# A decoder step on eight cores: the sample row of four gate chunks moved from TensorE to VectorE, and B's up-projection requested earlier

## The chip, the cores and the metric

The kernel runs on the eight cores of one Trainium2 chip, the same program on each. Core c computes the prompt tokens 128c to 128c + 127 and the one new token of sample sequence c; no core sends anything to another. The metric is the device time of the slowest core in microseconds.

## The reference, cut to what matters

One layer of a decoder runs for a prompt of 1024 tokens and for eight sample sequences of one new token each, with the same weights. All numbers are float32, D = 1024, four heads of 128 in either branch.

```python
h = rms(x, w_norm)
aq, ak, av, az, bq, bk, bv, bz, bb, ba, ga, gb = split(h @ w_in)   # 4x512, 4x512, 4, 4, 1024, 1024
...
o_a = rms(diff_attend(rope(rms(aq)), keys, values, lam), a_subln) * (1 - lam_init) * silu(az)
o_b = rms(gated_delta(bq, bk, bv, beta, g), b_onorm) * silu(bz)
y = sigmoid(ga) * (o_a @ w_up_a) + sigmoid(gb) * (o_b @ w_up_b)
out = x + y @ w_out
```

Branch A is causal differential attention: two softmaxes over 64 features each per head, the second subtracted with a weight lam. For the sample token its keys and values come from a paged cache of 4096 tokens. Branch B is a gated DeltaNet, for the prompt in chunks and for the sample as one step of its state. Both results are gated, projected up, mixed by the merge gates ga and gb and projected out. The sample token needs every column of h @ w_in, so each weight that is loaded for the prompt is also multiplied with the sample's column.

## The kernel before, in words

**Weights.** w_in is cut into twelve chunks of 512 columns, in the order BK, AQ, BQ, BV, AV, AK, AZ, BZ, GA0, GA1, GB0, GB1, and each chunk into eight units k of 128 rows: a unit is a tile of 128 x 512. The last six chunks (AZ and BZ, the branch gates; GA0 to GB1, the merge gates) are needed for the core's own 128 tokens and its sample token alone. They are loaded in 24 pairs of units, 512 KB each, into a ring of eleven slots (`pair_buffer`): slots 0 to 2 lie in wraw, slots 3 to 10 in wmem, which the scan's key projection uses until then.

**The own tokens' product.** `own_units` (L1820) multiplies xown with the units of a chunk, one matmul of 128 x 512 for each unit into bank n % 2 (L1827). After every fourth unit it runs four `sample_unit`s (L1483): each has four matmuls, one per 128 columns, whose stationary operand is one column of the sample's x (L1493), at four column positions of the array, into row 32g of bank 7. A chunk's eight sample units accumulate there. `sample_row` on ScalarE (L647) copies the row out, scaled. A sample unit raises `raw_used`, and this is what SP waits for before it loads the next pair into the same slot.

**The scan.** The keys of eight token tiles are projected while the DeltaNet scan runs over eight chunks (the loop at L1857). In each step t TensorE runs scan_r, scan_w (L1789) and scan_s (L1796), each behind a VectorE operation, with a key tile between them; the values of the sample's cache are multiplied in, too, two pages at a time, gathered on GpSimd's queue into a ring of two. In the last step the units of AZ stand in the place of a key tile: units 0 to 5 (pairs 0 to 2) ahead of scan_w, units 6 and 7 (pair 3) right behind it.

**The heads.** Behind the scan, for each head h of branch A, TensorE's order is: own_chunk(BZ + h), the scores of head h + 1 (L1907), the transposes of the softmax weights of head h (`weights_T`, L1929), their product with the values (`attend`, L1940), and a little of the sample's DeltaNet step. Beside it VectorE adds the mask (L1346) and takes the maxima (L1347) of a head, ScalarE takes two exponentials (L884), and VectorE combines the two softmaxes (L1356). The transposes of head h wait for this combination; the scores of head h + 1 overwrite the banks that the exponentials of head h read. `attend(h)` waits until ScalarE has copied out the sample row of chunk BZ + h, as both use bank 7. Then come the last chunk GB1, the transposes of both branches' outputs, the up-projections (L2002) and the sample's (L2011), and the output projection (L2023).

**What sets the order.** Every engine's instructions are written out by hand and run in that order; semaphores are counted. All loads but the gathers stand in one program on SP. From the scan on it reads: pairs 0 to 2; mask; stores of the sample's values and keys; pairs 3 to 10, when the last key tile is done with wmem (`kt_ready`); store of the keys (read back by ScalarE's first exponential as `kout_st`); the sample's state and its convolution rows; store of the state; then B's up-projection in four pieces, each followed by two pairs; A's up-projection in four pieces, each followed by a pair; the output projection. B's up-projection lies in the memory of LT, of which scan_w of step t reads the t-th eighth.

Of the kernel before, what the change touches and what calls it, by code (L numbers as in the profile page):

```python
# [33 lines left out]
KD = D // P  # L34
# [60 lines left out]
def _program(nc, a, ctx):  # L95
# [28 lines left out]
    def once(name):  # L124

        return next((s[group], names.index(name) + 1) for group, names in ONCE.items() if name in names)
# [132 lines left out]
    wout = big[:, 0:KD * D].rearrange("p (k n) -> p k n", k=KD)  # L259
    wupa = xmem[:, 1, :, 0:W].rearrange("p (k c) n -> p k c n", k=AH)  # L260
    wupb = LT.rearrange("p c h n -> p (c h n)").rearrange("p (k c n) -> p k c n", k=AH, c=2)
    pb0, pbx = kwork[:, 0:SEQ], kwork[:, SEQ:2 * SEQ]
    amask, PT = prod[:], pages[:, 0]
    late = [xmem[:, 0, k, 0:W] for k in range(KD)]
# [18 lines left out]
    def h3(ap):  # L283
        return ap.rearrange("p (h n) -> p h n", h=AH)
# [4 lines left out]
    def hbank(b):  # L289
        return h3(ps[:, b, :])  # L290
# [110 lines left out]
    def _(sp):  # L401
        def load(dst, src, name):
            sp.dma_start(dst, src).then_inc(s[name], 16)
# [17 lines left out]
        def store(dst, src):  # L421
            load(dst, src, "out_st")
            outs.append(dst)
# [22 lines left out]
        def own_pairs(i0, i1):  # L446

            for i in range(i0, i1):
                n, k = divmod(2 * i, KD)
                if i < RAW_PAIRS:  # L450
                    sp.wait_ge(s["raw_used"], AK * KD + KD - WRING + 2 * i + 2)
                    weights_split(sp, AK, KD - WRING + 2 * i + 1)
                elif i < OWN_PAIRS:
                    sp.wait_ge(s["kt_ready"], NT)
                else:
                    sp.wait_ge(s["raw_used"], AZ * KD + 2 * (i - OWN_PAIRS) + 2)
                load(pair_buffer(i), a["w_chunks"][AZ + n, :, k:k + 2, :], f"own_in{i % OWN_PAIRS}")

        own_pairs(0, RAW_PAIRS)
# [5 lines left out]
        store(a["out_vs"], srow[ROWS, AV, :])  # L465
        sp.wait_ge(*once("sk_done"))
        store(a["out_ks"], srow[ROWS, AK, :])
        own_pairs(RAW_PAIRS, OWN_PAIRS)
        sp.wait_ge(s["krot_done"], NT)
        load(a["out_k"], ksrc[OWN % 2], "kout_st")  # L470
# [8 lines left out]
        store(a["out_ssm"], S)  # L479
        sp.wait_ge(*once("go_ready"))  # L480
        pairs = iter(range(OWN_PAIRS, (NCHUNK - AZ) * KD // 2))
        for k in range(AH):
            load(wupb[:, k], a["w_up_b"][:, k], "wupb_in")
            for i in (next(pairs), next(pairs)):
                own_pairs(i, i + 1)
        for k in range(AH):
            load(wupa[:, k], a["w_up_a"][:, k], "wupa_in")
            i = next(pairs)
# [14 lines left out]
        for c, n in enumerate((BQ, BK, BV)):  # L503
            store(a["out_convs"][2, c], srow[ROWS, n, :])
        sp.wait_ge(s["own_ready"], NCHUNK - AZ)
        load(x_own, a["x_own"], "xo_in")
        sp.wait_ge(*once("xs_clear"))
        load(xs[ROWS], a["x_smp"].rearrange("o (c g d) -> (o g) c d", c=2, g=AH), "xs_in")
# [135 lines left out]
    def _(act):  # L644
        link = Link(act, s["a_"])

        def sample_row(n):  # L647

            act.wait_ge(s["raw_used"], (n + 1) * KD)
            nc.scalar.activation(sample_row_of(n), ps[:, 7, 0:HD], ACT.Copy, scale=rsB).then_inc(s["s_evac"], 1)  # L650

        def weights_hi(n, k0, k1):
# [248 lines left out]
        for h in range(AH):  # L901
# [10 lines left out]
            if h == 1:  # L912
# [3 lines left out]
                for c in range(2):  # L916
                    ins = nc.scalar.activation(sT[:, c, :], ps[:, 6, c * HD:(c + 1) * HD], ACT.Copy)
                ins.then_inc(once("sT_ready")[0], 1)
        sample_row(GB1)
        own_gate(GB1)  # L920

        act.wait_ge(s["oT_mm"], 1)
# [2 lines left out]
        nc.scalar.activation(soT, ps[:, 6, 0:2 * HD].rearrange("p (c n) -> p c n", c=2), ACT.Copy).then_inc(once("soT_ready")[0], 1)  # L925
        act.wait_ge(s["oT_mm"], 2)
        nc.scalar.activation(oaT, hbank(5), ACT.Copy).then_inc(s["oT_done"], 1)
        act.wait_ge(s["s_evac"], NCHUNK)
        nc.scalar.activation(sgt, srow_late[:, GA0 - AZ:], ACT.Tanh, scale=0.5).then_inc(once("sgt_ready")[0], 1)
        for i in range(2):  # L930
# [7 lines left out]
    def _(dve):  # L938
# [419 lines left out]
        def silu_z(i):  # L1358

            dve.wait_ge(s["own_evac"], i + 1)  # L1360
            V.scalar_tensor_tensor(late[i], late[i], 1.0, bank(i % 2), ALU.add, ALU.mult).then_inc(s["z_ready"], 1)

        sy3 = sy.rearrange("p (c d) -> p c d", c=3)
        sth3 = sth.rearrange("p (c d) -> p c d", c=3)
        su_row = sth[:, HD:2 * HD]
# [65 lines left out]
        silu_z(1)  # L1431
        combine(1)
        sample_qkv()
        maxes(2)
        combine(2)
        dve.wait_ge(s["zw_ready"], 2)
        V.tensor_tensor(ob, ob, h3(z_b), ALU.mult).then_inc(once("ob_done")[0], 1)
        maxes(3)
        sample_step()
        combine(3)  # L1440
        sample_branches()
        dve.wait_ge(s["o_evac"], AH)
        V.tensor_scalar(osq, osq, 1.0 / HD, EPS, ALU.mult, ALU.add).then_inc(once("o_mean")[0], 1)
# [2 lines left out]
        dve.wait_ge(*once("ors_ready"))  # L1446
        link(V.tensor_tensor(oa, oa, bc(ors, P), ALU.mult))
        V.scalar_tensor_tensor(oa, oa, rstd7, h3(z_a), ALU.mult, ALU.mult).then_inc(once("oa_done")[0], 1)

# [24 lines left out]
    def _(pe):  # L1476
# [6 lines left out]
        def sample_unit(n, k):  # L1483

            if k == 0:
                if n:
                    pe.wait_ge(s["s_evac"], n)

                if n > BZ:
                    pe.wait_ge(s["o_evac"], n - BZ)  # L1490
            weights_landed(pe, n, k)
            for g in range(AH):
                ins = T.matmul(ps[32 * g:32 * g + 1, 7, 0:HD], xcol[:, k:k + 1], raw(n, k)[:, g * HD:(g + 1) * HD],  # L1493
                               start=(k == 0), stop=(k == KD - 1), tile_position=(0, 32 * g))
            ins.then_inc(s["raw_used"], 1)

        def split_product(dst, left, right, first, last, **more):

# [321 lines left out]
        def own_units(n, k0, k1):  # L1820

            if n == AZ and k0 == 0:
                pe.wait_ge(*once("xown_ready"))
                pe.wait_ge(s["k_evac"], OWN)
            for k in range(k0, k1):
                weights_landed(pe, n, k)
                ins = T.matmul(bank(n % 2), xown[:, k, :], raw(n, k), start=(k == 0), stop=(k == KD - 1))  # L1827
                if k == KD - 1:
                    ins.then_inc(s["own_ready"], 1)
                if k % 4 == 3:  # L1830
                    for u in range(k - 3, k + 1):
                        sample_unit(n, u)

# [122 lines left out]
        for h in range(AH):  # L1956
            own_chunk(BZ + h)
            if h + 1 < AH:
                score(h + 1)
            weights_T(h, 0)  # L1960
            weights_T(h, 1)
            attend(h)
            if h == 0:

                T.matmul(ps[:, 6, 0:HD], combm[:], srow[:, AQ, :], start=True, stop=True).then_inc(once("sa_mm")[0], 1)
            if h == 1:

                pe.wait_ge(*once("sy_done"))
                for c in range(2):
                    ins = T.transpose(ps[:, 6, c * HD:(c + 1) * HD], sy[:, c * HD:(c + 1) * HD], ident)  # L1970
                ins.then_inc(once("sT_mm")[0], 1)
            if h == 2:

                pe.wait_ge(*once("sT_ready"))
                pe.wait_ge(s["s0_in"], 16)
                for c in range(2):
                    for g in range(AH):
                        ins = T.matmul(ps[32 * g:32 * g + 1, 6, c * HD:(c + 1) * HD], sT[:, 1 - c, 32 * g:32 * g + 1], S0[:, g, :],
                                       start=True, stop=True, tile_position=(0, 32 * g))
                ins.then_inc(once("kS_ready")[0], 1)  # L1980
# [17 lines left out]
        for m, (src, w) in enumerate(((obT, wupb), (oaT, wupa))):  # L1998
            pe.wait_ge(s["oT_done"], m + 1)
            for i in range(2):  # L2000
                for k in range(AH):
                    ins = T.matmul(bank((2, 0)[m] + i), src[:, k, :], w[:, k, i, :], start=(k == 0), stop=(k == AH - 1))  # L2002
                if m:
                    ins.then_inc(s["up_ready"], 1)

        pe.wait_ge(*once("soT_ready"))
        for i, w in enumerate((wupa, wupb)):
            for c in range(2):
# [132 lines left out]
```

## Time and profile before

| | |
|---|---|
| time, median of 3 runs | 483.13 us (478.16 to 483.14) |
| profiled execution | 481.64 us |
| its span on the slowest core (7) | 480.1 us |
| spans of the eight cores | 473.2 to 480.1 us |
| TensorE busy | 441.3 us, 92% of the span |
| VectorE busy | 297.4 us, 62% |
| ScalarE busy | 158.1 us, 33% |
| GpSimd busy | 151.3 us, 32% |
| DMA, mean over the span | 126 GB/s |

The span runs from the first to the last instruction of the core; the execution's own time has in it what lies around the span. In the profile PE is TensorE's matmuls, PEld its loads of the stationary operand, DVE VectorE, ACT ScalarE, POOL GpSimd and SP the engine that issues the loads. Busy shares are taken over the whole span, which has stages of different kinds: the feature projections and the convolution up to about 180 us, the inverse of the chunk systems up to 275, the scan up to 368, the heads up to 438, the projections to the end. One matmul of 128 x 512 in float32 shows as two records.

### The profile page before, as it was taken

The page shows a single profiled execution, that of the slowest core. Times are in us where ns is not written, and L with a number is a line of the kernel's source. Part 1 is how long each engine was busy: PE and PEld are TensorE (multiplying, and loading weights), DVE is VectorE, ACT ScalarE, POOL GpSimd, SP SyncE. Part 2 cuts the span into 40 slices and gives each one's busy share as a digit, 9 for nine tenths or more (in the row PEclk, how much of TensorE's full clock was granted, in tenths as well). Part 3 has the DMA queues.
Part 4 walks back from the last instruction along what each step waited for, and adds up shares of the span by engine and source line. Part 5 has one row for each costly group of instructions (what it writes and reads, how often), then busy time and mean ns, then how long its engine had stood idle before and what let it go on. Part 6 is the DMA issues. An engine that isn't in the chain of part 4 may idle for free.

```text
span 480.1 us, 9863 instructions; the slowest of 8 cores (473.2 to 480.1 us)
## 1 busy us (share of the span) xinstructions
PE 441.3 (92%) x3627; PEld 311.8 (65%) x3627; DVE 297.4 (62%) x551; ACT 158.1 (33%) x317; POOL 151.3 (32%) x112
## 2 busy tenths in 40 slices
PE   0999989969899996997999989999998999999997
PEld 0777765647788874886487867888865455554553
DVE  2893077741879999888698476555564776740310
ACT  3860044335652243442144422222213333422010
POOL 0000100066568679765465124444230110010000
PEclk9988899988999999999999999999999999999999
DMA  7972002776012324343216304444267999931001
GB/s 176 279 203 70 24 23 44 193 188 193 13 18 61 131 89 128 97 148 98 100 48 166 114 11 127 138 132 132 89 154 286 240 261 270 365 143 47 0 9 39
DMA packets 26399, 60.56 MB, mean 126 GB/s; under 512 B 7272, under 2 KB 7664, under 8 KB 26352
## 3 DMA queue, kind: packets, MB, share of 16 engines
q1 hardware_dynamic: 21744, 43.15, 31.2%
q0 software_dynamic: 4608, 16.78, 11.0%
q8 instruction: 30, 0.49, 0.5%
q14 instruction: 17, 0.14, 0.1%
HBM read 57.78 MB, written 2.14 MB: 125 GB/s over the span
## 4 chain that ended last, share of the span: by engine, by line
PE 69%; DVE 18%; issue 6%; ACT 3%; DMA 3%; DVEq 1%; POOL 0%; SPq 0%; ACTq 0%; POOLq 0%
PE ps L1500 23%; PE ps L1827 9%; PE ps L1493 5%; DVE big L959 4%; PE ps L2023 3%; PE ps L2002 3%; DVE kwork L1167 2%; DVE sc L1118 2%; DVE ps L1166 2%; PE ps L1526 2%; PE ps L1809 2%; PE ps L1656 2%; PE ps L1641 2%; PE ps L1940 2%; PE ps L1907 2%
## 5 line engine op out<-in xcount | busy, mean ns | idle before, releaser
L523 POOL TENSOR_TENSOR sm<-sm,half 128x8 f32<-128x8 f32 (+3 forms) x18 | 24.1, 1341 | 170.1 <-DVE sm L977 67.6
L1500 PE MATMUL ps<-xhi,whi 128*128 128x512 f32 x128 | 55.0, 430 | 7.4 <-DVE wlo L392 7.4
L1500 PE MATMUL ps<-whi,xhi 128*128 128x512 f32 x128 | 54.9, 429 | 3.8 <-POOL wlo L392 3.8
L1500 PE MATMUL ps<-xhi,wlo 128*128 128x512 f32 x128 | 52.4, 410 | 0.0
L1500 PE MATMUL ps<-xlo,whi 128*128 128x512 f32 x128 | 52.3, 409 | 0.0
L1500 PE MATMUL ps<-wlo,xhi 128*128 128x512 f32 x128 | 50.3, 393 | 0.7 <-issue 0.7
L1500 PE MATMUL ps<-whi,xlo 128*128 128x512 f32 x128 | 50.1, 391 | 0.0
L392 POOL TENSOR_TENSOR wlo<-wraw,whi 128x512 fp32r<-128x512 f32 x24 | 38.0, 1613 | 13.4 <-ACT whi L660 13.4
L959 DVE SCALAR_TENSOR_TENSOR big<-vmem,cst,big 128x1024 f32<-128x1024 f32 x24 | 39.0, 1627 | 2.5 <-ACT utail L683 0.6
L1500 PEld LDWEIGHTS ps<-xhi,whi 128*128 128x128 f32 x128 | 25.7, 201 | 14.3 <-issue 9.6
L1500 PEld LDWEIGHTS ps<-whi,xhi 128*128 128x128 f32 x128 | 24.0, 187 | 14.2 <-issue 10.3
L1827 PE MATMUL ps<-wmem,xmem 128*128 128x512 f32 x64 | 29.6, 602 | 0.0
L1500 PEld LDWEIGHTS ps<-xlo,whi 128*128 128x128 f32 x128 | 25.6, 200 | 5.9
L1500 PEld LDWEIGHTS ps<-xhi,wlo 128*128 128x128 f32 x128 | 25.8, 201 | 4.6
L1500 PEld LDWEIGHTS ps<-wlo,xhi 128*128 128x128 f32 x128 | 24.0, 188 | 5.6
L536 POOL DMA_INDIRECT pages<-in_cache_v,ridx x16 | 16.2, 1014 | 35.6 <-PE ps L1809 24.3
L1500 PEld LDWEIGHTS ps<-whi,xlo 128*128 128x128 f32 x128 | 24.1, 189 | 3.5
L1493 PE MATMUL ps<-wraw,xcol 128*1 128x128 f32 x512 | 22.2, 275 | 3.9 <-DMA wraw<-in_w_chunks 3.0
L1493 PEld LDWEIGHTS ps<-wraw,xcol 128*1 128x1 f32 x512 | 9.1, 82 | 21.4 <-issue 20.0
L557 POOL TENSOR_TENSOR prod<-pages,qB 128x1024 f32<-128x1024 f32 x8 | 20.2, 2525 | 8.5 <-DVE sc L1118 5.0
L1827 PEld LDWEIGHTS ps<-wmem,xmem 128*128 128x128 f32 x64 | 11.5, 190 | 13.4 <-issue 13.4
L536 POOL DMA_INDIRECT pages<-in_cache_k,ridx x14 | 15.5, 1110 | 14.0 <-POOL prod L557 4.7
(381 smaller groups left out, 875.2 us busy)
## 6 DMA issues: line engine op xcount, KB each, us to landing
wraw<-in_w_chunks SPq DMA_DIRECT2D x48, 256.0 KB, 3.5
wmem<-in_w_chunks SPq DMA_DIRECT2D x16, 512.0 KB, 12.2
big<-in_xT SPq DMA_DIRECT2D x8, 512.0 KB, 8.5
wraw<-in_w_chunks SPq DMA_DIRECT2D x8, 512.0 KB, 11.9
big<-in_w_out SPq DMA_DIRECT2D x8, 512.0 KB, 12.0
big<-in_w_up_b SPq DMA_DIRECT2D x4, 512.0 KB, 12.3
xmem<-in_w_up_a SPq DMA_DIRECT2D x4, 512.0 KB, 16.0
ld_dram<-big SPq DMA_DIRECT2D x32, 16.0 KB
```

Of the source, the lines that this page charges most:

```text
L392: ops.tensor_tensor(wlo[:, k, :], raw(n, k), whi[:, k, :].bitcast(F32), ALU.subtract).then_inc(s[lo_signal(n)[0]], 1)
L523: return nc.gpsimd.tensor_tensor(dst, src, n, ALU.pow).then_inc(signalled(signal), 1)
L536: nc.gpsimd.indirect_dma_start(page_buffer(g) if name == "cache_k" else pages[:, slot, :], None, a[name], bass.IndirectOffsetOnAxis(ap=rid ...
L557: nc.gpsimd.tensor_tensor(products(g).rearrange("p (a n) -> p a n", a=TPR), pages[:, g % PAGE_RING, :].rearrange("p (a n) -> p a n", a=TPR ...
L959: ins = V.scalar_tensor_tensor(yv, ub[:, f % 2, tap:tap + SEQ], convw[:, AH + f, tap:tap + 1], yv, ALU.mult, ALU.add)
L1118: V.tensor_reduce(sc[:, TPR * g:TPR * g + TPR, :].rearrange("p a e -> p (a e)"), products(g).rearrange("p (e d) -> p e d", d=DH), AX_X, AL ...
L1166: link(V.tensor_tensor(o3, bc(BP[:, j, j + 1:32], m), XB3[:, j, 0:m].unsqueeze(1).to_broadcast([P, n, m]), ALU.mult))
L1493: ins = T.matmul(ps[32 * g:32 * g + 1, 7, 0:HD], xcol[:, k:k + 1], raw(n, k)[:, g * HD:(g + 1) * HD], start=(k == 0), stop=(k == KD - 1), ...
L1500: ins = T.matmul(dst, left[u], right[v], start=first and i == 0, stop=last and i == 2, **more)
L1827: ins = T.matmul(bank(n % 2), xown[:, k, :], raw(n, k), start=(k == 0), stop=(k == KD - 1))
L2002: ins = T.matmul(bank((2, 0)[m] + i), src[:, k, :], w[:, k, i, :], start=(k == 0), stop=(k == AH - 1))
L2023: ins = T.matmul(bank(i), yT[:, k * P:(k + 1) * P], wout[:, k, i * W:(i + 1) * W], start=(k == 0), stop=(k == KD - 1))
```

## The change

The four merge-gate chunks GA0 to GB1 get no sample units. In their place `sum_chunk` on VectorE multiplies each unit (128 x 512) with the sample's column of x, one value for each partition, and adds up the eight products in a tile `sums`, of which there are two, in a free part of xmem. `sample_sum` on TensorE then folds the 128 partitions of the sum with a column of ones: four matmuls for a chunk, into the rows of bank 7 where the sample units wrote. Sums and folds are put into the hand-written orders as the diff shows. The pairs that take over a slot of GA0 or GA1 wait for the own product (`own_used`, `own_ready`) and for VectorE (`summed`) instead of `raw_used`. ScalarE's copy of the last sample row moves behind the copies of the transposed outputs. On SP the four pieces of B's up-projection move ahead of pairs 3 to 10, each behind the scan_w that reads its part of LT last (`w_ready`).

```diff
+    sums = [xmem[:, 1, 2 * i:2 * i + 2, SEQ - 2 * HD:] for i in range(2)]
...
                 else:
-                    sp.wait_ge(s["raw_used"], AZ * KD + 2 * (i - OWN_PAIRS) + 2)
+                    j = AZ * KD + 2 * (i - OWN_PAIRS)
+                    if j < GA0 * KD:
+                        sp.wait_ge(s["raw_used"], j + 2)
+                    elif j % KD == KD - 2:
+                        sp.wait_ge(s["own_ready"], j // KD - AZ + 1)
+                    else:
+                        sp.wait_ge(s["own_used"], (j // KD - GA0) * 3 + j % KD // 2 + 1)
+                    if j >= GA0 * KD:
+                        sp.wait_ge(s["summed"], j + 2 - GA0 * KD)
...
         store(a["out_ks"], srow[ROWS, AK, :])
+        for k in range(AH):
+            sp.wait_ge(s["w_ready"], 2 * k + 2)
+            load(wupb[:, k], a["w_up_b"][:, k], "wupb_in")
         own_pairs(RAW_PAIRS, OWN_PAIRS)
...
-        for k in range(AH):
-            load(wupb[:, k], a["w_up_b"][:, k], "wupb_in")
-            for i in (next(pairs), next(pairs)):
-                own_pairs(i, i + 1)
+        for _ in range(2 * AH):
+            i = next(pairs)
+            own_pairs(i, i + 1)
...
         sp.wait_ge(s["own_ready"], NCHUNK - AZ)
+        sp.wait_ge(s["summed"], (NCHUNK - GA0) * KD)
...
         def sample_row(n):
-            act.wait_ge(s["raw_used"], (n + 1) * KD)
+            if n < GA0:
+                act.wait_ge(s["raw_used"], (n + 1) * KD)
+            else:
+                act.wait_ge(s["row_mm"], n - GA0 + 1)
...
-        sample_row(GB1)
         own_gate(GB1)
...
         nc.scalar.activation(oaT, hbank(5), ACT.Copy).then_inc(s["oT_done"], 1)
+        sample_row(GB1)
...
+        def sum_chunk(n):
+            total = sums[n % 2]
+            if n >= GA0 + 2:
+                dve.wait_ge(s["row_mm"], n - GA0 - 1)
+            for k in range(KD):
+                j = (n - GA0) * KD + k
+                weights_landed(dve, n, k)
+                product = raw(n, k).rearrange("p (c m) -> p c m", c=2)
+                if k:
+                    dve.wait_ge(s["summed"], j)
+                    ins = V.scalar_tensor_tensor(total, product, xcol[:, k:k + 1], total, ALU.mult, ALU.add)
+                else:
+                    ins = V.tensor_scalar(total, product, xcol[:, 0:1], None, ALU.mult)
+                ins.then_inc(s["summed"], 1)
...
         sample_qkv()
+        sum_chunk(GA0)
         maxes(2)
         combine(2)
         dve.wait_ge(s["zw_ready"], 2)
         V.tensor_tensor(ob, ob, h3(z_b), ALU.mult).then_inc(once("ob_done")[0], 1)
+        sum_chunk(GA1)
         maxes(3)
         sample_step()
         combine(3)
+        sum_chunk(GB0)
         sample_branches()
...
         V.scalar_tensor_tensor(oa, oa, rstd7, h3(z_a), ALU.mult, ALU.mult).then_inc(once("oa_done")[0], 1)
+        sum_chunk(GB1)
...
+        def sample_sum(n):
+            pe.wait_ge(s["s_evac"], n)
+            pe.wait_ge(s["o_evac"], n - BZ)
+            pe.wait_ge(s["summed"], (n - GA0 + 1) * KD)
+            for g in range(AH):
+                ins = T.matmul(ps[32 * g:32 * g + 1, 7, 0:HD], ones[:, 0:1], sums[n % 2][:, g // 2, g % 2 * HD:(g % 2 + 1) * HD],
+                               start=True, stop=True, tile_position=(0, 32 * g))
+            ins.then_inc(s["row_mm"], 1)
...
                 ins = T.matmul(bank(n % 2), xown[:, k, :], raw(n, k), start=(k == 0), stop=(k == KD - 1))
+                if n >= GA0 and k in (1, 3, 5):
+                    ins.then_inc(s["own_used"], 1)
                 if k == KD - 1:
                     ins.then_inc(s["own_ready"], 1)
-                if k % 4 == 3:
+                if k % 4 == 3 and n < GA0:
                     for u in range(k - 3, k + 1):
                         sample_unit(n, u)
...
             own_chunk(BZ + h)
             if h + 1 < AH:
                 score(h + 1)
+            if h:
+                sample_sum(BZ + h)
             weights_T(h, 0)
             weights_T(h, 1)
             attend(h)
...
+        sample_sum(GB1)
         pe.wait_ge(*once("soT_ready"))
```

## Rows read from the trace of the kernel before

**Rows 1.** The profile page, part 1: busy us (share of the span) x instructions, by engine.

```profile
PE 441.3 (92%) x3627; PEld 311.8 (65%) x3627; DVE 297.4 (62%) x551; ACT 158.1 (33%) x317; POOL 151.3 (32%) x112
```

**Rows 2.** The chain of waits, end of scan to GB1: start us, us, engine, line, count.

```profile
359.67 0.89 PE ps L1789 x8
...
360.56 1.72 PE ps L1827 x4
...
389.04 0.98 PE ps L1493 x32
...
437.14 0.98 PE ps L1493 x32
```

**Rows 3.** Waits of TensorE: line, releaser, us in total, times, longest.

```profile
PE ps L1493 <- DMA wraw<-in_w_chunks: 3.0, 2, 2.3
```

**Rows 4.** Timeline of TensorE, 394 to 439 us: start, us, line, operands, count, idle before.

```profile
394.57 1.99 PE L1907 MATMUL ps<-big,qT 64*128 64x512 f32 x8
...
396.48 1.09 PE L1929 MATMUL ps<-early,kwork 128*128 128x128 f32 x8
...
411.16 1.09 PE L1929 MATMUL ps<-early,kwork 128*128 128x128 f32 x8
...
414.66 0.62 PE L1978 MATMUL ps<-cosk,pages 128*1 128x128 f32 x16
...
424.44 1.09 PE L1929 MATMUL ps<-early,kwork 128*128 128x128 f32 x8
...
438.06 0.66 PE L1526 MATMUL ps<-early,t2s 128*128 128x128 f32 x4
```

**Rows 5.** Timeline of VectorE, 399 to 432 us.

```profile
399.29 2.29 DVE L1346 TENSOR_TENSOR ps<-ps,prod 128x2048 f32<-128x2048 f32 x1
...
406.66 0.17 DVE L1354 RECIPROCAL sm<-sm 128x2 f32<-128x2 f32 x1 [2.68 <-ACT kwork L884]
...
408.51 0.68 DVE L1437 TENSOR_TENSOR t2s<-t2s,xmem 128x512 f32<-128x512 f32 x1
...
415.96 0.34 DVE L1398 TENSOR_SCALAR xmem<-ps,sm 128x128 f32<-128x128 f32 x1
...
418.72 0.17 DVE L1354 RECIPROCAL sm<-sm 128x2 f32<-128x2 f32 x1
...
430.58 0.69 DVE L1447 TENSOR_TENSOR t2s<-t2s,sm 128x512 f32<-128x512 f32 x1 [0.63 <-POOL sm L523]
...
431.37 0.75 DVE L1448 SCALAR_TENSOR_TENSOR t2s<-t2s,sm,xmem 128x512 f32<-128x512 f32 x1
```

**Rows 6.** Timeline of ScalarE, 392 to 405 us.

```profile
392.91 0.20 ACT L884 ACTIVATION_READ_ACCUMULATOR kwork<-ps,sm 128x1 f32 x1
...
401.07 0.44 ACT L917 ACTIVATE pages<-ps 128x128 f32<-128x128 f32 x2
...
404.19 1.11 ACT L884 ACTIVATE kwork<-ps,sm 128x1024 f32<-128x1024 f32 x1 [2.68 <-DVE sm L1347]
```

**Rows 7.** Timeline of SP's DMA queue, at 349 us.

```profile
349.56 7.34 SPq L403 DMA_DIRECT2D wmem<-in_w_chunks  x8
```

**Rows 8.** DMA issues: second wmem request of cores 7, 6, 2: KB, us to landing.

```profile
wmem<-in_w_chunks SPq DMA_DIRECT2D x1, 512.0 KB, 9.2
...
wmem<-in_w_chunks SPq DMA_DIRECT2D x1, 512.0 KB, 5.9
...
wmem<-in_w_chunks SPq DMA_DIRECT2D x1, 512.0 KB, 9.8
```

**Rows 9.** Timeline of TensorE, at 106 us.

```profile
106.50 0.60 PE L1493 MATMUL ps<-wraw,xcol 128*1 128x128 f32 x8 [2.27 <-DMA wraw<-in_w_chunks]
```

**Rows 10.** Windows of one microsecond: length, busy by engine, PEclk, DMA share, GB/s.

```profile
105.00:106.00 1.00, 0.00 (x0) 0.00 (x0) 0.00 (x0) 0.00 (x0) 1.00 (x2) 0.50 1.01 170
...
110.00:111.00 1.00, 1.00 (x4) 0.86 (x5) 0.16 (x1) 0.94 (x4) 1.00 (x2) 0.67 0.74 209
...
226.00:227.00 1.00, 0.00 (x0) 0.00 (x0) 0.69 (x5) 0.00 (x0) 0.00 (x0) 1.00 0.29 33
```

## The prediction, made before the changed kernel was run

> **What bounds the kernel now.** First the busy shares: TensorE is busy for 92% of the span, the next engine for 62% [rows 1]. A share says little of one stage, so next the chain of waits, in order of time. From the last step of the scan to the end it runs through TensorE nearly without a break; in it stand eight blocks of 32 small matmuls (L1493), 0.98 us each, two in each of the four gate chunks GA0 to GB1 [rows 2]. So this work is on the path, and taking it away is worth 8 x 0.98 = 7.8 us, if TensorE then has something to do. TensorE waits for weights on a DMA twice in the whole execution, 3.0 us together [rows 3], both before 107 us; in the tail no weight is late. Last the timelines of VectorE and ScalarE beside TensorE's from 390 us on: who is ready when TensorE could come sooner. VectorE is the one with no room: its score-mask addition for head 2 (L1346) starts at 399.29 with no idle time ahead of it [rows 5], though the scores were done at 394.57 + 1.99 = 396.6 [rows 4].
>
> The profiled execution took 481.64 us, 1.5 more than its span; the median of the runs shown is 483.13 and the lowest 478.16. I reckon from 481.64.
>
> **Part 1: units removed.** Minus 7.8 us on TensorE, as above. Each of the four folds is 4 matmuls with one stationary column; 16 such took 0.62 [rows 4], so 0.15, and 0.2 with its semaphore: +0.8 in all.
>
> **Part 2: the sums on VectorE.** The nearest row to one product is L1448, a scalar-tensor-tensor of 128x512 in SBUF: 0.75. The gap of two linked instructions is 431.37 - 430.58 - 0.69 = 0.1 [rows 5]. So a step is 0.86; the first, with one tensor, I take at 0.8: 0.8 + 7 x 0.86 = 6.8 us a chunk, 27 in all. Lower end: 0.8 for each step, as L1447 takes, and half of that for the first, 6.0. Upper end: 0.24 for the gap, twice what is seen, 7.9. I take 6.8, since L1448 is the same operation.
>
> What counts is where they stand. The sum of GA0 is queued on VectorE ahead of head 2's maxima, that of GA1 ahead of head 3's, that of GB0 ahead of the sample branch; and on TensorE the fold of GA0, GA1 and GB0 stands *ahead* of the weight transposes (L1929) of heads 1, 2 and 3, which need nothing of it. So TensorE waits three times for a sum. In the times of the kernel before:
> - Head 1. Chunk GA0 ends 2 us sooner, but the scores of head 2 wait for the exponentials that end at 392.91 + 0.20 [rows 6]: 393.1 to 395.1. Then the fold waits. VectorE gets to the sum at 399.29 and ends it at 406.1. The transposes start at 406.4 instead of 396.48 [rows 4]: 9.9 late.
> - Head 2. ScalarE now copies the sample row and the gate just ahead of the page copies, 0.3 more, so attend and ScalarE's work after it run 10.2 late: its last copy (L917) ends at 401.07 + 0.44 + 10.2 = 411.7, and the exponentials start at 411.8 instead of 404.19, 7.6 late [rows 6]. (The maxima, 406.1 + 4.9 = 411.0, are ready before.) The combination and the multiplication after it (L1437) end at 408.51 + 0.68 + 7.6 = 416.8; the sum of GA1 ends at 423.6. TensorE has finished chunk GA1 and head 3's scores at about 419.5 and waits. Transposes at 423.9 instead of 411.16: 12.7 late.
> - Head 3. The maxima end at 423.6 + 4.7 = 428.3, when the state products (L1978) are ready too: 415.28 + 13.0. The sample step takes 418.72 - 415.96 = 2.8, so the combination starts at 431.1 and, with 1.85, ends at 433.0; the sum of GB0 ends at 439.8. Transposes at 440.1 instead of 424.44 [rows 4]: 15.6 late.
> - Chunk GB1 is again 2.0 shorter: at its end (438.06 before) 13.6 late. Its own fold stands after the up-projection; its sum starts when the output norm is through, near 448, and ends near 455, while the up-projection's 32 matmuls, at 1.72 / 4 = 0.43 each like those of L1827 [rows 2], run for 14 us from 453 on: cost 0.2. Tail: +13.8, the 7.8 saved being counted in it.
>
> The sample row's copy on ScalarE, moved behind the output transposes' copies, costs nothing: between these and the copies of yT ScalarE has no work. If that cover went, the sample gates (L1462) would be late.
>
> **Part 3: the up-projection's requests.** Four loads of 512 KB move ahead, on SP's queue, past eight weight pairs (3 to 10), the key store, the state load, the seven loads of the sample convolution and a store. Their old place gives nothing back, as no weight was late there. In the new one the first three go out after steps 1, 3 and 5 of the scan, beside the gathers of cached values on GpSimd's queue: 0 to 2 us if a gather is late; I take 0, as TensorE waits for none of them now. The fourth waits for scan_w of the *last* step, 359.67 + 0.89 [rows 2]. Only behind it comes pair 3, which before was requested at 349.56 [rows 7], and which TensorE needs next after that very scan_w, at 360.56 [rows 2]. Pair 3 goes out second, near 361.0. The second request of the burst before took 9.2 us to land, on other cores 5.9 and 9.8 [rows 8]. Landing near 370.3, TensorE stands still for 9.9 us (6.6 to 10.5); I take the slowest core's own row. Behind it stand the last steps of the scan, and after them everything. The pairs behind pair 3 are used from 370.7 + 9.9 on and land well before.
>
> **SP's new waits on sums** hold pairs 19 to 23 and behind them three pieces of A's up-projection and all of the output projection. Pair 23 waits for the second product of GA1, near 418.5 in the old times; GB1 needs it at about 448, the output projection its last piece at about 473. Cover of 25 us and more, against 12 us to land: 0.
>
> **The clock.** Before 106.50 us TensorE was idle for 2.27 us amid thin work [rows 9], and the granted clock was at 0.50, 1.2 GHz. It came back to 2.4 GHz only some two thirds into the microsecond from 110, whose mean is 0.67 [rows 10]. 4.2 us at half rate cost 2.1. But in an idle stretch of 3 us about 226 us, between dense matmuls, it stayed at 1.00 [rows 10]. The two waits of some 10 us should cost 2.1 each; the two of 4 us, nearer the second row, nothing.
>
> The Trainium skill, in "TensorE: Matmul & The Clock Gate" (Part 1), has it that throttled is the default and activity lifts it. By that rule the short waits restart at half rate too, and the sum would be 4.2 more; by the row about 226 us it would not.
>
> **Sum**: 9.9 + 2.1 (pair 3) + 13.8 + 2.1 (sums) = 27.9; 481.6 + 27.9 = **509.5 us**.
>
> **The rivals.**
> - *Bare gain* (faster): the fold never waits, since the products run in VectorE's idle time, and pair 3 lands in time. 481.6 - 7.8 + 0.8 = 474.6. For it: VectorE is idle for 38% of the span. Against: not there; it decides from the point where GA0's eighth product is done by 395.1, 11 us before VectorE's order allows. 4%.
> - *Sums hidden, pair 3 late*: 474.6 + 12.0 = 486.6. 5%.
> - *Pair 3 in time, sums late*: the fourth piece would have to be free before the last scan_w; only other code would do that. 481.6 + 13.8 + 2.1 = 497.5. 10%, for a landing far quicker than the rows.
> - *Half the clock after each of the four waits*: the two short ones cost 2.1 each as well, 513.7. For it: the fall at 103 us needed no longer idle time than they have. Against: the row about 226 us. 12%.
> - The forecast: 67%, with bounds of its own: 481.6 + 6.6 + 11.6 (sums of 6.0, no clock) = 500, and 481.6 + 10.5 + 17.1 (sums of 7.9) + 4.2 + 2 (gathers) = 515. The last 2% are for none of these.
>
> **Range and chances.** 495 to 516 takes in the forecast, the clock's rival, and the late sums with quick products (497.5 - 2.2); it leaves out the first two and the odd rest, some 15%. A measurement of this kernel tells about 1% from no change: faster by more than that only by the bare gain, 4%; within 1% by part of the second rival, 3%; slower 93%.
>
> **What would show it.** TensorE idle ahead of L1827 for some 10 us after the last scan_w, released by a DMA into wmem; three idle stretches ahead of the fold, of about 11, 4 and 4 us, released by VectorE's products; L1346 of head 2 with the products right ahead of it; granted clock at 0.50 after the two long waits. I'm wrong if TensorE doesn't wait ahead of the folds, or if a product takes half of 0.75.

## The result and the profile after

The changed kernel is slower: 510.07 us, median of six runs (from 509.25), against 483.13 for the kernel before; the ratio is 1.059, with the interval 1.053 to 1.065. The ratio compares the means of the fast runs, 510.27 and 481.74 us: one run of the changed kernel, 535.27, and two of the kernel before, 485.70 and 494.70, are in the chip's slower state and stay out of it. The profiled execution of the changed kernel took 512.25 us, span 510.6 on core 7, the same core as in the profile before; the spans of the eight cores lie between 499.1 and 510.6 us. The two spans differ by 30.5 us, and that is what the following lines have to account for.

The page of the kernel after, part 1, answers to [rows 1]: busy us (share of the span) x instructions.

```profile
PE 449.2 (88%) x3403; PEld 316.5 (62%) x3403; DVE 319.9 (63%) x583; ACT 158.3 (31%) x317; POOL 151.3 (30%) x112
```

TensorE has 224 records fewer than before and is nevertheless busy for 8 us longer; VectorE has 22.5 us more. TensorE did less in more time because its clock was lower: the mean granted clock of core 7 fell from 0.983 to 0.942. Its share fell from 92% to 88% because it waited. Where it waited is in the view of its waits (line, releaser, us in total, times, longest), which answers to [rows 3]:

```profile
PE ps L1538 <- DVE xmem L1389: 17.5, 3, 10.0
...
PE ps L1872 <- DMA wmem<-in_w_chunks: 8.0, 1, 8.0
```

L1538 is the fold, L1389 a product of the sum, L1872 the own tokens' matmul (L1827 before). There are three waits for sums and one for pair 3, as forecast. Their places are in TensorE's timeline (start, us, line, operands, count, idle before and its releaser), which answers to [rows 4] and to the first half of [rows 2]:

```profile
358.97 1.05 PE L1834 MATMUL ps<-t2s,big 128*128 128x128 f32 x8
368.02 3.75 PE L1872 MATMUL ps<-wmem,xmem 128*128 128x512 f32 x4 [7.99 <-DMA wmem<-in_w_chunks]
...
378.29 3.62 PE L1954 MATMUL ps<-big,qT 64*128 64x512 f32 x8 [1.29 <-ACT big L853]
...
418.05 0.61 PE L1538 MATMUL ps<-xmem,ones 128*1 128x128 f32 x8 [10.03 <-DVE xmem L1389]
418.58 1.97 PE L1976 MATMUL ps<-early,kwork 128*128 128x128 f32 x8
420.59 3.11 PE L1987 MATMUL ps<-vmem,pages 128*128 128x128 f32 x16
...
436.94 0.61 PE L1538 MATMUL ps<-xmem,ones 128*1 128x128 f32 x8 [3.39 <-DVE xmem L1389]
437.47 1.97 PE L1976 MATMUL ps<-early,kwork 128*128 128x128 f32 x8
439.48 3.75 PE L1987 MATMUL ps<-vmem,pages 128*128 128x128 f32 x16
...
455.12 0.60 PE L1538 MATMUL ps<-xmem,ones 128*1 128x128 f32 x8 [4.12 <-DVE xmem L1389]
455.65 1.97 PE L1976 MATMUL ps<-early,kwork 128*128 128x128 f32 x8
457.66 3.34 PE L1987 MATMUL ps<-vmem,pages 128*128 128x128 f32 x16
...
468.56 0.60 PE L1571 MATMUL ps<-early,t2s 128*128 128x128 f32 x4
```

Behind every one of the four waits the same instructions take nearly twice as long: the transposes of a head's weights 1.97 instead of 1.09 [rows 4], and the first rows behind pair 3, 3.75 instead of 1.88. Two rows of the kernel before to set against 368.02 and 378.29:

```profile
360.40 1.88 PE L1827 MATMUL ps<-wmem,xmem 128*128 128x512 f32 x4
...
368.80 1.99 PE L1907 MATMUL ps<-big,qT 64*128 64x512 f32 x8 [1.29 <-ACT big L838]
```

The windows of two microseconds say why (length, busy by engine, then PEclk, the granted clock, DMA share, GB/s):

```profile
368.00:370.00 2.00, 1.98 (x3) 0.97 (x4) 0.00 (x0) 0.00 (x0) 0.00 (x0) 0.50 1.12 174
378.00:380.00 2.00, 1.71 (x6) 0.86 (x7) 0.53 (x3) 0.77 (x2) 1.01 (x1) 0.62 0.97 284
392.00:394.00 2.00, 2.00 (x10) 0.77 (x9) 1.69 (x4) 0.32 (x1) 0.00 (x0) 0.81 0.87 178
418.00:420.00 2.00, 1.95 (x15) 1.55 (x16) 2.00 (x1) 1.09 (x3) 0.00 (x0) 0.50 1.00 383
438.00:440.00 2.00, 1.96 (x9) 1.59 (x8) 1.89 (x2) 1.67 (x4) 0.00 (x0) 0.50 0.97 262
458.00:460.00 2.00, 2.00 (x11) 2.00 (x11) 0.21 (x1) 0.31 (x1) 0.00 (x0) 0.50 0.00 0
```

The clock stands at 0.50, 1.2 GHz, behind each wait, the two short ones too, and it also drops at 378 us behind a pause of 1.29 us. At 392 us it stands at 0.81.

VectorE's timeline shows what the fold waits for, and answers to [rows 5]:

```profile
411.43 0.48 DVE L1391 TENSOR_SCALAR xmem<-wmem,xcol 128x512 f32<-128x512 f32 x1
412.01 4.17 DVE L1389 SCALAR_TENSOR_TENSOR xmem<-wmem,xcol,xmem 128x512 f32<-128x512 f32 x5
416.29 1.61 DVE L1389 SCALAR_TENSOR_TENSOR xmem<-wraw,xcol,xmem 128x512 f32<-128x512 f32 x2
417.82 2.29 DVE L1361 TENSOR_TENSOR ps<-ps,prod 128x2048 f32<-128x2048 f32 x1
...
433.47 3.32 DVE L1389 SCALAR_TENSOR_TENSOR xmem<-wmem,xcol,xmem 128x512 f32<-128x512 f32 x4
...
449.08 5.89 DVE L1389 SCALAR_TENSOR_TENSOR xmem<-wmem,xcol,xmem 128x512 f32<-128x512 f32 x7
```

The eight products of GA0 run from 411.43 to 417.82, 6.4 us, without a gap: VectorE came to them late and worked through them. The mask of head 2 (L1361) stands right behind. The last products of GA1 and GB0 end at 436.8 and 455.0, and the folds start 0.15 us behind each. And SP's queue shows the four early pieces and the pairs behind them:

```profile
290.84 69.59 SPq L404 DMA_DIRECT2D big<-in_w_up_b  x4
360.52 7.69 SPq L404 DMA_DIRECT2D wmem<-in_w_chunks  x8
```

The first row merges four requests; the last of them goes out at 360.10, only when the last scan_w is through (358.97 + 1.05 = 360.0), and the eight pairs, from pair 3 on, start at 360.52 where they started at 349.56 before [rows 7].

Setting the start of the same instruction in TensorE's two timelines side by side splits the 30.5 us:

| stretch | predicted | measured |
|---|---|---|
| up to the last scan_w | 0 | -0.5 |
| idle ahead of pair 3 | 9.9 | 8.0 |
| half clock right behind it, up to head 0's scores | 2.1 | 2.0 |
| head 0's scores (3.62 for 1.99) | 0 | 1.6 |
| from there to GA0 (clock 0.81 from 391 us) | 0 | 1.0 |
| GA0 to the transposes of head 1 (wait 10.03) | 9.9 | 10.0 |
| attend 1 at half clock | 2.1 | 1.5 |
| GA1 to the transposes of head 2 (wait 3.39) | 2.8 | 2.7 |
| attend 2 at half clock | 0 | 2.3 |
| GB0 to the transposes of head 3 (wait 4.12) | 2.9 | 2.6 |
| attend 3 at half clock | 0 | 1.5 |
| GB1, without its sample units | -2.0 | -2.3 |
| up-projection, last fold, to the end | 0.2 | 0.0 |

(For heads 2 and 3 and GB1 the predicted column is the step between the lateness forecast for one head and the next. The measured column adds up to 30.4.)

### The profile page after: what moved, and what is told of

The parts are those of the page before. It is cut to its first block, busy times and chain, and to the rows that moved or that the text cites. A ratio compares the mean times of both kernels' runs of the same rounds, so it can differ in the third digit from the quotient of the medians.

```text
span 510.6 us, 9491 instructions; the slowest of 8 cores (499.1 to 510.6 us)
## 1 busy us (share of the span) xinstructions
PE 449.2 (88%) x3403; PEld 316.5 (62%) x3403; DVE 319.9 (63%) x583; ACT 158.3 (31%) x317; POOL 151.3 (30%) x112
## 3 DMA queue, kind: packets, MB, share of 16 engines
q0 software_dynamic: 4608, 16.78, 10.2%
## 4 chain that ended last, share of the span: by engine, by line
PE 62%; DVE 21%; issue 6%; DMA 4%; ACT 4%; DVEq 1%; POOL 0%; SPq 0%; ACTq 0%; POOLq 0%
PE ps L1545 22%; PE ps L1872 5%; DVE big L974 4%; DVE xmem L1389 3%; PE ps L1528 3%; PE ps L2073 3%; PE ps L2051 3%; PE ps L1987 2%; DVE kwork L1182 2%; DVE sc L1133 2%; DVE ps L1181 2%; PE ps L1571 2%; DMA big<-in_xT 2%; PE ps L1854 2%; PE ps L1701 2%
## 5 line engine op out<-in xcount | busy, mean ns | idle before, releaser
L393 POOL TENSOR_TENSOR wlo<-wraw,whi 128x512 fp32r<-128x512 f32 x24 | 38.0, 1617 | 10.7 <-ACT whi L675 10.7
L1872 PE MATMUL ps<-wmem,xmem 128*128 128x512 f32 x64 | 32.4, 656 | 8.0 <-DMA wmem<-in_w_chunks 8.0
L1872 PEld LDWEIGHTS ps<-wmem,xmem 128*128 128x128 f32 x64 | 12.8, 206 | 24.4 <-issue 24.4
L548 POOL DMA_INDIRECT pages<-in_cache_v,ridx x16 | 16.2, 1013 | 35.7 <-PE ps L1854 24.3
L1528 PE MATMUL ps<-wraw,xcol 128*1 128x128 f32 x432 | 19.0, 273 | 3.3 <-DMA wraw<-in_w_chunks 2.6
L1310 DVE SCALAR_TENSOR_TENSOR qB<-qB,exal,ps 128x128 f32<-128x128 f32 x32 | 9.0, 343 | 17.9 <-PE ps L1932 13.5
```

Source lines behind the costliest of these rows:

```text
L393: ops.tensor_tensor(wlo[:, k, :], raw(n, k), whi[:, k, :].bitcast(F32), ALU.subtract).then_inc(s[lo_signal(n)[0]], 1)
L548: nc.gpsimd.indirect_dma_start(page_buffer(g) if name == "cache_k" else pages[:, slot, :], None, a[name], bass.IndirectOffsetOnAxis(ap=rid ...
```

## The experiments

The theory: the time comes from two places that have nothing to do with each other, the wait for pair 3, which the early request of the up-projection's fourth piece makes, and the sums, which stand ahead of head 2's and head 3's work on VectorE and are awaited on TensorE ahead of transposes that don't need them; behind each wait TensorE runs at half clock for a while. Against it: that the product itself is too dear, wherever it stands; that one of the two parts makes all of it; that it is the early loads' traffic beside the gathers, not the order.

Each ratio below is against the kernel before as it ran beside the experiment, at 480.11 or 479.96 us, some 3 us less than in the result. The expected times of the first two experiments were reckoned from the higher level, and their medians lie 0.5 to 0.6 us under the ranges; the ratios are what counts.

**Only the order on SP's queue changed back.** The change, with pairs 3 to 10 requested ahead of the fourth piece:

```diff
         for k in range(AH):
+            if k == AH - 1:
+                own_pairs(RAW_PAIRS, OWN_PAIRS)
             sp.wait_ge(s["w_ready"], 2 * k + 2)
             load(wupb[:, k], a["w_up_b"][:, k], "wupb_in")
-        own_pairs(RAW_PAIRS, OWN_PAIRS)
```

> The changed kernel, with pairs 3 to 10 requested ahead of the fourth piece of B's up-projection instead of behind it. Theory (two queues: pair 3 stands behind a load that waits for the last scan_w; the folds stand ahead of the transposes and wait for VectorE): TensorE's 8.0 us idle for pair 3 go, with 2.0 at half clock behind them and perhaps 2.6 of the slower clock that follows: 497.5 to 500 us. Rival (VectorE's sums are the whole loss, and what TensorE waits for at pair 3 it would wait for elsewhere): 508 to 510, no change.

496.94 us against 480.11, ratio 1.035 (1.032 to 1.038). There is no wait for pair 3 left, on any core. On the slowest core (1) TensorE waits for the three sums and for gathered values:

```profile
PE ps L1539 <- DVE xmem L1390: 19.0, 3, 10.7
...
PE ps L1855 <- DMA pages<-in_cache_v,ridx: 2.9, 2, 1.7
```

and the clock behind the first and the third wait of this kernel (10.66 and 4.12 us long):

```profile
408.00:410.00 2.00, 2.00 (x11) 2.00 (x10) 1.02 (x1) 0.00 (x0) 0.00 (x0) 0.50 0.94 148
442.00:445.00 3.00, 2.93 (x15) 2.56 (x14) 1.59 (x5) 1.44 (x3) 0.78 (x1) 0.51 0.00 0
```

So the place of one request is worth some 12 us: the ratios differ by 0.024, which is 11.6 of 480 us, and the medians by 510.07 - 496.94 = 13.1. A fall to half clock right after a wait of 4.12 us is here again, in a kernel without the wait for pair 3. The last row of the waits is new: TensorE waits 2.9 us for gathered values in the scan, at most 0.5 on any core of the kernel before.

**Only the up-projection moved.** The kernel before, with its four requests moved as in the change, and the sample units left on TensorE:

```diff
+        for k in range(AH):
+            sp.wait_ge(s["w_ready"], 2 * k + 2)
+            load(wupb[:, k], a["w_up_b"][:, k], "wupb_in")
         own_pairs(RAW_PAIRS, OWN_PAIRS)
...
-        for k in range(AH):
-            load(wupb[:, k], a["w_up_b"][:, k], "wupb_in")
-            for i in (next(pairs), next(pairs)):
-                own_pairs(i, i + 1)
+        for _ in range(2 * AH):
+            i = next(pairs)
+            own_pairs(i, i + 1)
```

> The kernel before, with the move of the four pieces of B's up-projection alone; no sums. Theory: the wait for pair 3 and the clock behind it, 8.0 + 2.0 to 4.6 on 483.1: 493 to 496 us, and nothing given back by the emptier DMA queue in the tail. Rival (a prefetch that is ahead of its use by 80 us can only be free): 481 to 484.

492.46 against 480.11, ratio 1.023 (1.020 to 1.026): 12.4 us. TensorE's waits on the slowest core (6), and its clock in two windows:

```profile
PE ps L1829 <- DMA wmem<-in_w_chunks: 9.8, 1, 9.8
...
PE ps L1811 <- DMA pages<-in_cache_v,ridx: 2.2, 4, 1.3
```

```profile
367.00:370.00 3.00, 0.00 (x0) 0.00 (x0) 0.00 (x0) 0.00 (x0) 0.00 (x0) 0.50 0.98 137
382.00:385.00 3.00, 3.00 (x9) 1.06 (x6) 1.34 (x3) 0.03 (x1) 0.97 (x1) 0.59 0.96 280
```

The wait is 5.6 to 9.8 us long over the eight cores. The second window is the one with the scores of head 0: the clock falls a second time there too, on cores 1, 3, 5 and 6, in a kernel without any sum on VectorE.

**Only the sums moved.** The change, with the up-projection requested where the kernel before requests it:

```diff
-        for k in range(AH):
-            sp.wait_ge(s["w_ready"], 2 * k + 2)
-            load(wupb[:, k], a["w_up_b"][:, k], "wupb_in")
         own_pairs(RAW_PAIRS, OWN_PAIRS)
...
-        for _ in range(2 * AH):
-            i = next(pairs)
-            own_pairs(i, i + 1)
+        for k in range(AH):
+            load(wupb[:, k], a["w_up_b"][:, k], "wupb_in")
+            for i in (next(pairs), next(pairs)):
+                own_pairs(i, i + 1)
```

> The changed kernel with B's up-projection requested where it was before; sums and folds as in the change. Theory: as e1_pairs_first without the early pieces beside the gathers, which cost its slowest core 2.9 us of waiting for cached values: 494 to 497 us. Rival (the emptied DMA queue in the tail was worth something): 498 to 502, slower than e1_pairs_first.

497.25 against 479.96, ratio 1.037 (1.033 to 1.041): 17.3 us, a quarter of a microsecond above the 494 to 497 that the theory gave. With the 12.4 of the other part that is 29.7; the product of the two ratios, 1.061, lies in the interval of the whole change. The two parts add, and neither makes all of it. Compared with the first experiment, which has the same sums and also three early pieces, there is no difference (1.035 and 1.037, the intervals overlap): the early pieces' traffic beside the gathers makes waits of up to 2.9 us on single cores, but none that shows in the time.

**One fold at the end.** The first experiment's kernel, with a sum tile for each chunk and the four folds together behind the up-projection; the sums stay where they are on VectorE:

```diff
-    sums = [xmem[:, 1, 2 * i:2 * i + 2, SEQ - 2 * HD:] for i in range(2)]
+    sums = [xmem[:, 1, 2 * i:2 * i + 2, SEQ - 2 * HD:] for i in range(4)]
...
             if h + 1 < AH:
                 score(h + 1)
-            if h:
-                sample_sum(BZ + h)
             weights_T(h, 0)
...
-        sample_sum(GB1)
+        sample_sums()
```

> As e1_pairs_first, with four tiles of sums and one fold of all four behind the up-projection; VectorE's sums stay where they are. Theory (fold and VectorE's order both cost): TensorE no longer waits ahead of the transposes, but head 2's and head 3's maxima are still 6.4 us late each; transposes of head 3 some 7 us later than before, minus 2 for GB1: 486 to 490 us. Rival A (the fold's place is all): 475, all of the 7.8 us gained. Rival B (VectorE's order alone sets it): no better than e1_pairs_first, 497 to 500.

487.19 against 480.11, ratio 1.014 (1.012 to 1.017). It gives back 9.8 us of the 16.8 that the first experiment's kernel loses, but is still slower than before, without any wait on a fold. TensorE's timeline:

```profile
412.82 3.78 PE L1953 MATMUL ps<-big,qT 64*128 64x512 f32 x8 [6.74 <-ACT kwork L897]
...
431.71 1.70 PE L1975 MATMUL ps<-early,kwork 128*128 128x128 f32 x8 [3.54 <-DVE kwork L1371]
```

The scores of head 3 now wait for head 2's exponentials. ScalarE's timeline shows that the exponentials wait for VectorE's maxima, and VectorE's timeline, behind it, why these come late:

```profile
410.38 1.11 ACT L897 ACTIVATE kwork<-ps,sm 128x1024 f32<-128x1024 f32 x1 [10.01 <-DVE sm L1362]
```

```profile
399.10 0.48 DVE L1389 TENSOR_SCALAR xmem<-wmem,xcol 128x512 f32<-128x512 f32 x1
399.68 4.17 DVE L1387 SCALAR_TENSOR_TENSOR xmem<-wmem,xcol,xmem 128x512 f32<-128x512 f32 x5
403.96 1.61 DVE L1387 SCALAR_TENSOR_TENSOR xmem<-wraw,xcol,xmem 128x512 f32<-128x512 f32 x2
405.49 2.29 DVE L1361 TENSOR_TENSOR ps<-ps,prod 128x2048 f32<-128x2048 f32 x1
407.89 2.29 DVE L1362 TENSOR_REDUCE sm<-ps 128x2 f32<-128x2048 f32 x1
```

The maxima of head 2 (L1362) stand behind the eight products, and ScalarE is idle for 10.01 us, where it was idle for 2.68 in the kernel before [rows 6]. So the place of the sum on VectorE has a price of its own; taking away TensorE's wait on the fold doesn't lift it.

**A sum of one product.** The first experiment's kernel, with one of the eight products in each chunk, in the places of the change; the other seven are left out, so the sample's merge gates lack them:

```diff
-            for k in range(KD):
-                j = (n - GA0) * KD + k
+            for k in range(0, KD, 2):
                 weights_landed(dve, n, k)
...
+            product = raw(n, 0).rearrange("p (c m) -> p c m", c=2)
+            V.tensor_scalar(total, product, xcol[:, 0:1], None, ALU.mult).then_inc(s["summed"], 1)
```

> As e1_pairs_first, with folds in their place, but of the eight products of a chunk only the first is made; products 1 to 7 are left out of the sample's gates. A sum then takes 0.6 us. Theory: the fold of GA0 still waits until VectorE is through with the sample's q, k, v, 4 us behind the scores; head 1's transposes 3.7 late, head 2's 2.3, head 3's 0.8, and GB1 2.0 shorter: 479 to 483 us, about the kernel before, in spite of 7.8 us less on TensorE. Rival (the products' price is the whole loss): 475.

480.72 against 480.11, ratio 1.001 (0.999 to 1.003). Without seven eighths of the products the kernel is as fast as the one before, so these products cost 16.2 us in that order (496.94 - 480.72), of 28 x 0.855 = 23.9 us that they take on VectorE. But it has 7.8 us of units less on TensorE and gains nothing by it. TensorE's timeline:

```profile
399.20 0.60 PE L1533 MATMUL ps<-xmem,ones 128*1 128x128 f32 x8 [4.80 <-DVE xmem L1387]
399.74 1.97 PE L1971 MATMUL ps<-early,kwork 128*128 128x128 f32 x8
...
414.00 0.40 PE L1533 MATMUL ps<-xmem,ones 128*1 128x128 f32 x8
```

The first fold waits 4.80 us for a product of 0.48, since that is queued on VectorE behind the small operations of `sample_qkv`; the transposes behind the wait are at half clock again. The second fold waits for nothing. Head 1's transposes come 4.1 us later against the start of GA0 than in the kernel before, and what stands behind them up to GA1 takes 1.7 us longer; GA1, GB0 and GB1 give back 1.9, 1.8 and 2.3. The place alone is thus enough to eat the gain.

**The sums in VectorE's gaps.** The kernel with one fold at the end, the up-projection requested as before, and the products put where VectorE waits for an exponential or has ended its share of a head: two each ahead of branch B's output norm, after `silu_z(0)` and after `silu_z(1)`, three after the maxima of head 2, two after the combination of head 3, three after the sample branches and the last eighteen behind branch A's output norm.

```diff
         maxes(1)
         silu_z(1)
+        sum_steps(2)
         combine(1)
         sample_qkv()
-        sum_chunk(GA0)
         maxes(2)
+        sum_steps(3)
         combine(2)
...
-        sum_chunk(GB1)
+        sum_steps((LAST - GA0) * KD - 14)
```

> As e4_late_fold, with B's up-projection requested as in the kernel before and VectorE's 32 products spread over places where VectorE waited: two ahead of head 0's maxima, two, two and three while ScalarE takes the exponentials of heads 0 to 2, two behind head 3's combination, three behind the sample branch, eighteen behind the output norm. Theory (place, not price): TensorE has 7.8 us less to do and meets no new wait, but two products in the exponentials' place of a head can hold its combination by some tenths, and eighteen products of 0.86 end about when the first half of the up-projection does: 473 to 476 us, faster than before by 1 to 1.5%. Rival (VectorE has no room for 27 us wherever it stands): 480 or more.

473.06 against 479.96, ratio 0.988 (0.983 to 0.992): faster than both kernels, by 6.9 us than the one before. That is the bare gain of the prediction's first rival (7.8 - 0.8 = 7.0). Three rows of VectorE's timeline show three products between head 2's maxima and the end of its exponentials:

```profile
400.32 1.59 DVE L1388 SCALAR_TENSOR_TENSOR xmem<-wraw,xcol,xmem 128x512 f32<-128x512 f32 x2
401.83 0.48 DVE L1390 TENSOR_SCALAR xmem<-wraw,xcol 128x512 f32<-128x512 f32 x1
403.07 0.17 DVE L1367 RECIPROCAL sm<-sm 128x2 f32<-128x2 f32 x1 [0.76 <-ACT kwork L895]
```

VectorE still waits 0.76 us for ScalarE after them, so these three are free. TensorE's timeline, with the scores and transposes of the same stretch and the late fold of all four chunks:

```profile
364.81 1.99 PE L1957 MATMUL ps<-big,qT 64*128 64x512 f32 x8 [1.29 <-ACT big L849]
...
403.05 1.99 PE L1957 MATMUL ps<-big,qT 64*128 64x512 f32 x8 [0.35 <-ACT kwork L895]
405.40 1.06 PE L1979 MATMUL ps<-early,kwork 128*128 128x128 f32 x8 [0.37 <-DVE kwork L1369]
...
443.05 1.05 PE L1541 MATMUL ps<-xmem,ones 128*1 128x128 f32 x32
```

In these rows no idle time of more than 1.3 us is left, the fold waits for nothing, and the eight transposes take 1.06 us, as at full clock.

**Three chunks of four.** The same, but GB1's sample row is left on TensorE's units:

```diff
-LAST = NCHUNK
+LAST = GB1
...
-                if k % 4 == 3 and n < GA0:
+                if k % 4 == 3 and (n < GA0 or n == GB1):
                     for u in range(k - 3, k + 1):
                         sample_unit(n, u)
```

> As e6_spread_sums, with GA0, GA1 and GB0 alone summed by VectorE; GB1 keeps its sample units on TensorE. Theory: 2.0 us of the gain go, and VectorE's last ten products end well ahead of the up-projection: 475 to 477 us. Rival (the last eighteen products of e6_spread_sums make the merge late): faster than e6_spread_sums.

475.60 against 479.96, ratio 0.992 (0.989 to 0.994). The fourth chunk's sum is worth another 2.5 us (475.60 - 473.06), about the 2 x 0.98 us of its two blocks of units, though the intervals of the two ratios just overlap. Nothing shows that its eight products, which run in one piece at the end, cost anything.

## Why the prediction was right, and where its steps missed

- **Which waits, and where.** The four waits came where the prediction put them, each with the releaser that it named, and the two parts add as its sum has it: 12.4 and 17.3 us alone, and their ratios multiply to 1.061 where the whole change has 1.059.
- **Units and folds.** The experiment with the spread sums gives back what the two terms say, 6.9 for 7.0. The prediction took records for matmuls, though. One matmul shows as two records here, so a block of 32 is sixteen matmuls, and the up-projection's 32 are sixteen at 0.86; both times stay as they are. But the row of 16 records in 0.62 is eight matmuls, so the four of a fold should have been 0.3 and not 0.15. At half clock, behind its wait, a fold took 0.53 from its start to the next one's (418.05 to 418.58); all four in a row at the end of the spread kernel took 0.9, near the 0.8 of the sum.
- **The sum's 6.8 us** was 6.4: the steps go at 0.855 (412.01 to 416.29 for five), as reckoned from L1448 and the gap [rows 5], but the first, counted at 0.8, took 0.58 with its gap. A step of L1447, a product of two tensors, is 0.8; the first product has one tensor and a column, and its row shows 0.48.
- **Head 1's 9.9 us** was 10.0, with the reason given: VectorE came to the sum late. The idle time was 10.0 of the 11 forecast on core 7, and 9.6 to 10.7 over the eight. The experiment with one product shows the share of the place (4.80 us of wait even for a sum of 0.48), the one with the late fold that of VectorE's order behind it (ScalarE idle for 10.01).
- **Pair 3: 9.9 us of wait was 8.0.** The step that failed is the landing time. I took 9.2 us, the second request of the burst before on core 7 [rows 8]; here pair 3 was requested at 360.52 and TensorE went on at 368.02, 7.5 us later. In the burst before, pair 3 itself was the first request and landed in 6.7 us; behind the piece it took 7.4, nearer to that row than to the second one's. Over the cores of the after kernel the wait is 5.7 to 9.5 us, and 5.6 to 9.8 in the experiment with the early pieces alone, near the bounds given, 6.6 and 10.5.
- **The clock behind the two long waits** was 2.1 each in the sum and measured 2.0 and 1.5.
- **The clock behind the two short waits: 0 in the sum, 2.3 and 1.5 measured.** This step missed outright: after 3.39 and 4.12 us of idle time the clock stood at 0.50, and after 4.12, 4.80 and 6.74 us in the experiments too. The row I went by [rows 10], idle for 3 us at 1.00, is still true, but the waits here were a little longer than that row, and I put them on its side, though no row showed a wait of 4 us in dense work. The rival with half the clock after each of four waits had this mechanism right, at 3.8 us instead of its 4.2. Its 513.7, with a chance of 12%, is nearer to the profiled execution, 512.25, than the forecast's 509.5, with 67%. The Trainium skill's rule in "TensorE: Matmul & The Clock Gate" (Part 1), that throttled is the default and activity lifts it, agrees with these waits.
- **Two losses of clock were not in the sum at all**: 1.6 us at head 0's scores, and 1.0 from 391 us on (below).
- **Gathers 0, SP's waits 0, ScalarE's move 0.** From GB1's end to the end of the span the two kernels need the same 42.0 us, though SP stood for 20.1 us, in five waits, on products. In the first experiment the gathers cost one core 2.9 us, and nothing in the medians.

So the total came out near in part by errors that cancel: pair 3 and its clock 12.0 in the sum against 12.6 measured (less wait, more clock), the sums 15.9 against 18.3, and 0.5 of the scan the other way. Against the profiled execution, from whose counterpart it was reckoned, the sum is 2.7 us short (509.5 and 512.25). That the median, 510.07, lies only 0.6 from it is luck: the medians rose by 26.9, the profiled executions by 30.6.

## What to carry to other kernels

When work moves to an engine that is idle for a third of the time, ask at which place of its queue it will stand, who stands behind it, and how long before the result is needed that place comes; the free third is only worth something where the queue itself waits. A result that is needed at the end should be awaited at the end: with the same products the kernel was 17 us slower where they stood in the wrong place and were awaited early, and 7 us faster with them in the gaps. And a load whose buffer comes free late belongs behind every load that is needed sooner, since one request that waits holds the queue.

## What the runs showed of the hardware that I had not expected

- The granted clock fell to 0.50 at each of these idle stretches of TensorE in the tail: 3.39, 4.12, 8.0 and 10.0 us in the kernel after, 4.80, 6.74 and 9.8 in the experiments. In the kernel after the work behind one paid 1.5 to 2.3 us. An idle stretch of 3.0 us in the kernel before left it at 1.00 [rows 10].
- A pause of 1.29 us ahead of head 0's scores is in all these kernels, and with nothing ahead of it the scores take 1.99 us (above, in the kernel with the spread sums). Where a wait for pair 3 had ended some 10 us earlier, the clock fell a second time there: 3.62 us on core 7 of the kernel after, 0.59 in the window of the experiment with the early pieces. It did so on five of the eight cores of the kernel after; on cores 0, 4 and 5 it stayed at 1.00 behind the same pause. On those three, though, the clock had come back later: from pair 3 to the scores they took 11.1 to 11.2 us, the five others 10.2 to 10.5, and the kernel before 8.4. With the scores the three lost 2.7 to 2.8 us and the five 3.4 to 3.5, so the second fall cost some 0.7 us in all, less than the scores' own 1.6. What decides it was not tried, and stays open.
- On cores 6 and 7 of the kernel after, the clock stood at 0.81 from 391 to 406 us, between its two levels; the six others, cores 4 and 5 of the same die among them, stood at 1.00 or 0.50 in that time. The Trainium skill, in "TensorE: Matmul & The Clock Gate" (Part 1), has a third state at 13/16, 81.2%, for a whole die. The level agrees with this trace, the whole die does not. The kernel before shows 0.81 too, in its tail on cores 2 and 3 alone, twice for some 3 us (0.81 and 0.82 in the windows from 392 to 394 us, 0.81 from 406 to 408). In the kernel after it cost core 7 about 1 us ahead of GA0; why these cores, no run here tells.
